# Modulation weights carried by rows of the model dimension, four column sets per transfer

**Profiler page.** How to read it: one execution, slowest core, us unless ns; L and a number is a source line. 1 busy time by engine, 2 the same in 40 slices (tenths; PEclk the granted TensorE clock), 3 DMA queues, 4 the chain that set the end, 5 groups by cost and what they waited for, 6 DMA issues and landing times.

```text
span 1430.8 us, 40032 instructions
## 1 busy us (share of the span) xinstructions
PE 1303.1 (91%) x17444; PEld 823.4 (58%) x17444; DVE 474.6 (33%) x917; ACT 260.6 (18%) x552; POOL 202.7 (14%) x279
## 2 busy tenths in 40 slices
PE   2898989993699999999999999999999999999980
PEld 1696655682365566666556666655566666555640
DVE  0112434476233232332322223233232232332326
ACT  1123433303011111111111111111111111111212
POOL 2205112260101100000011000000100000001003
PEclk9899888995799999999999999999999999999995
DMA  9865166325799999999999999999999999999916
GB/s 330 320 224 175 60 234 237 140 92 192 271 395 423 422 423 423 423 422 423 423 423 422 423 423 421 422 423 423 420 422 423 423 423 422 423 423 422 423 48 220
DMA packets 81998, 497.97 MB, mean 348 GB/s; under 512 B 11972, under 2 KB 15060, under 8 KB 28896
## 3 DMA queue, kind: packets, MB, share of 16 engines
q1 hardware_dynamic: 60336, 437.98, 74.2%
q0 software_dynamic: 13232, 38.78, 7.5%
q10 hardware_dynamic: 8400, 20.82, 3.8%
HBM read 475.20 MB, written 23.25 MB: 348 GB/s over the span
## 4 chain that ended last, share of the span: by engine, by line
PE 88%; DMA 4%; DVE 2%; ACT 1%; issue 1%; POOL 0%; DVEq 0%; ACTq 0%; SPq 0%; POOLq 0%
PE ps L1752 47%; PE ps L1765 16%; PE ps L1770 7%; PE ps L1455 4%; PE ps L1668 3%; PE ps L1417 1%; DMA h_rows<-h_parts 1%; PE ps L1399 1%; DMA ring<-in_ada_w 1%; PE ps L1624 1%; PE ps L1552 1%; PE ps L1739 1%; PE ps L1495 1%; DVE y_got L1350 1%; DMA hm<-in_uq_w 1%
## 5 line engine op out<-in xcount | busy, mean ns | idle before, releaser
L1752 PE MATMUL ps<-ring,xT 128*32 128x256 f32 x9216 | 510.8, 380 | 6.6 <-DVE xT L1289 6.6
L1752 PEld LDWEIGHTS ps<-ring,xT 128*32 128x32 f32 x9216 | 343.8, 110 | 175.8 <-issue 9.5
L1765 PE MATMUL ps<-y_got,aT 128*32 128x512 f32 x2048 | 279.3, 593 | 0.0
L1303 DVE TENSOR_TENSOR raw<-ps,bias_row 128x768 f32<-128x768 f32 x64 | 61.3, 957 | 474.0 <-PE ps L1752 474.0
L1752 PE MATMUL ps<-y_got,xT 128*32 128x256 f32 x3072 | 176.9, 379 | 0.0
L1770 PE MATMUL ps<-y_got,aT 128*32 128x512 f32 x1024 | 168.6, 592 | 0.0
L1765 PEld LDWEIGHTS ps<-y_got,aT 128*32 128x32 f32 x2048 | 98.6, 109 | 96.8 <-issue 52.5
L1752 PEld LDWEIGHTS ps<-y_got,xT 128*32 128x32 f32 x3072 | 115.2, 110 | 53.2
L889 ACT ACTIVATE sig<-glu 128x384 f32<-128x384 f32 x64 | 33.5, 524 | 571.7 <-DVE glu L1306 571.7
L628 POOL COPY cur_idx<-slot_tok 128x3 int32 x32 | 6.0, 187 | 842.1 <-DVE xT L1289 842.1
L632 POOL DMA_INDIRECT x_slots<-h_rows,cur_idx x96 | 92.1, 960 | 46.4 <-POOL cur_idx L628 24.1
(11 more groups left out here) (276 smaller groups left out, 1009.0 us busy)
## 6 DMA issues: line engine op xcount, KB each, us to landing
ring<-in_moe_w SPq DMA_DIRECT2D x192, 1024.0 KB, 7.8
y_got<-in_moe_w SPq DMA_DIRECT2D x192, 1024.0 KB, 7.4
ring<-in_ada_w SPq DMA_DIRECT2D x24, 1024.0 KB, 9.7
y_rows<-y_blk ACTq DMA_DIRECT2D x32, 384.0 KB, 6.7
ring<-in_in_w SPq DMA_DIRECT2D x6, 960.0 KB, 9.4
y_rows<-qabs POOLq DMA_DIRECT2D x15, 384.0 KB, 13.0
latT<-in_cache_lat_t POOLq DMA_DIRECT2D x8, 512.0 KB, 3.7
lat<-in_cache_lat POOLq DMA_DIRECT2D x8, 512.0 KB, 4.5
```

The costliest lines, as they stand in the source:

```text
L1303: nc.vector.tensor_tensor(raw[:, f], gate_up(f), bias_row[:, f, :].unsqueeze(1).to_broadcast([P, NSUB, 2 * P]), ALU.add).then_inc(S["gu_em ...
L1752: ins = nc.tensor.matmul(out.rearrange("p (a n) -> p a n", a=8), xT[:, g, 2 * j + k, :], w[:, k, :, q, :], start=(j == 0 and k == 0), stop ...
L1765: nc.tensor.matmul(main[q * SUB:(q + 1) * SUB, :], a_of(kt0 + k, g), w[:, k, c, :], start=False, stop=(last and k == 1))
```

**Timings so far.**

| | before |
| --- | --- |
| median of 3 runs | 1424.9 us (1424.89 to 1434.28) |
| the profiled execution, its own time | 1432.75 us |
| its span | 1430.8 us |
| TensorE busy, share of the span | 1303.1 us, 91% |
| modulation products (L1399), 192 of them | 28.1 us busy, 28.3 us idle before them, three waits for their weights |
| bytes moved by DMA | 497.97 MB, 348 GB/s over the span |
| transfers of the modulation weights | 24 of 1024 KB |

**Reference program.**

```python
def adaln(c, w_ada, b_ada):                 # c: 9 rows x 1024, w_ada: 1024 x 6144
    mod = (jax.nn.silu(c) @ w_ada + b_ada)[:, None, :]
    return jnp.split(mod, 6, axis=-1)
...
hp = modulate(rms_norm(xp, g_attn_norm[l]), sh_ap, sc_ap)      # h * (1 + scale) + shift
...
xp = xp + gt_ap * (o @ w_out[l])
xp = ffn_sublayer(xp, sh_fp, sc_fp, gt_fp, ...)                # experts
```

**Modification.** A unit of the modulation now holds one row tile `kt` and all four column sets of a group, so that a round needs one unit. It is gathered from four arrays: for every partition four pieces of 512 floats (2 KB each), where before one piece of 2048 floats (8 KB) was read. A slot is given back after each round, where before four were given back together at the fourth round, and four after the eighth. Order and number of the products, their operands and the bytes are the same, as is the layout of the weights in device memory.

```diff
--- before.py
+++ after.py
@@ -367,7 +367,7 @@
     n_all = {w: sum(1 for _, e in jobs if e == w) for w in "va"}
 
     def ada_units(g):
-        return [("ada", 4 * g + j, f) for f in range(2) for j in range(4)]
+        return [("ada", g, kt) for kt in range(KT)]
 
     units = ada_units(0) + [("in", j) for j in range(6)] + ada_units(1) + ada_units(2) + [("out", j) for j in range(4)]
     unit_no = {k: i for i, k in enumerate(units)}
@@ -384,12 +384,12 @@
 
     def used_up(eng, key):
 
-        if key[0] == "ada" and key[2] == 0:
-            eng.wait_ge(S["ada_used"], key[1] // 4 + 1)
-        elif key[0] == "ada" and key[1] < 4:
+        if key[0] == "ada" and key[2] < KT - 1:
+            eng.wait_ge(S["ada_used"], (KT - 1) * key[1] + key[2] + 1)
+        elif key[0] == "ada" and key[1] == 0:
             filled(eng, "mod")
         elif key[0] == "ada":
-            eng.wait_ge(S["mod_extra"], key[1] // 4)
+            eng.wait_ge(S["mod_extra"], key[1])
         else:
             filled(eng, "u" if key[0] == "in" else "o", key[1], NT - 1)
 
@@ -469,7 +469,9 @@
             if n >= SLOTS:
                 used_up(sp, units[n - SLOTS])
             if key[0] == "ada":
-                src, dst = ada_w[key[1], key[2]], ring[:, n % SLOTS, :]
+                cols = slice(512 * (key[2] % 4), 512 * (key[2] % 4) + 512)
+                src = ada_w[4 * key[1]:4 * key[1] + 4, key[2] // 4, :, cols].rearrange("j p n -> p j n")
+                dst = ring[:, n % SLOTS, :].rearrange("p (j n) -> p j n", j=4)
             elif key[0] == "in":
                 src, dst = in_w[key[1]], ring[:, n % SLOTS, 0:KT * IN_COLS]
             else:
@@ -1391,14 +1393,12 @@
 
         def mod_round(g, f, k, out):
 
+            kt = 4 * f + k
+            unit_here(pe, ("ada", g, kt))
+            w = unit(("ada", g, kt)).rearrange("p (j n) -> p j n", j=4)
             for j in range(4):
-                if k == 0:
-                    unit_here(pe, ("ada", 4 * g + j, f))
-            for j in range(4):
-                w = unit(("ada", 4 * g + j, f)).rearrange("p (k n) -> p k n", k=4)
-                ins = nc.tensor.matmul(out[32 * j:32 * j + 32], cs[:, 4 * f + k, :], w[:, k, :], start=(f == 0 and k == 0),
-                                       stop=(f == 1 and k == 3))
-            if (f, k) == (0, 3):
+                ins = nc.tensor.matmul(out[32 * j:32 * j + 32], cs[:, kt, :], w[:, j, :], start=(kt == 0), stop=(kt == KT - 1))
+            if kt < KT - 1:
                 ins.then_inc(S["ada_used"], 1)
             return ins
```

**Outcome.** The edit saved 1.3% of the run time.

| | before | after |
| --- | --- | --- |
| median | 1427.38 us (4 runs, 1424.89 to 1434.28) | 1409.19 us (4 runs, 1407.48 to 1410.75) |
| ratio | | 0.9865, 95% interval 0.9838 to 0.9892 |
| the profiled execution: time, span | 1432.75 us, 1430.8 us | 1410.75 us, 1408.9 us |
| first product of the input projection | 49.58 us | 43.46 us |
| attention, from its first scores to the output projection | 150.34 to 280.24 us | 143.06 to 255.83 us |

The kernel is 1.35% faster, about 18 us by the medians. The profiled execution of before lies near the top of its runs, so the two profiles are 21.9 us apart; the terms are first read from that pair and then sized by the medians of the experiments.

A forecast was written before the change was run, and what follows sets the result against it. Before the experts TensorE was taken to set the pace, at the start the path through x's landing. 1424.9 - 18.2 (waits) - 3 (slow products) - 8 (start) gave about 1396 us, 8 times in 10 between 1385 and 1410.

The forecast's parts named there:

- the right two stages: Ahead of the experts: the attention, where TensorE waits for weights, and the start, where x lands late.
- 18.2 us of waiting: Attention, fifth rounds of groups 1 and 2: waits of 10.11 and 8.07 us for weights both go, all on the chain.
- 3 of slow products: Attention, behind both waits: rounds taking 1.94 us instead of 0.91 and products next to them speed up, 3 us estimated.
- 8 at the start: Start: x lands nearer 15 us than 25.18 beside 2 KB pieces; rounds end about 8 us sooner; called less sure.
- No loss from shorter pieces: Weight transfers: time per byte looks alike for x's and the weights' queues, so smaller pieces should cost nothing.
- the strongest way to slower: Start: 2 KB pieces under 40% of long ones' rate, group 0 some 25 us later, about 1429 us; slower by over 1%: 0.03.

**Why the total was in the range and its terms were not.**

The forecast was 1396 us in a range of 1385 to 1410; measured were 1409.19. It named the right two stages, but took 29 us from them, and 18 came. Forecast were 18.2 us of waiting, 3 of slow products and 8 at the start; measured were 7.0 (in the profile), 4.4 and 6.7 (by the experiments), together 18.1. So nearly the whole miss lies in the first term. That the time is still in the range, by 0.8 us, comes from the width of the range, and is luck as far as the working goes.

**The main cause of the gain** is that a round of the modulation needs one unit of weights instead of four. In the attention of the kernel before TensorE stood 4.94 and 2.03 us for weights whose slots came free one round too late, and then ran at half clock; after the change it never waits for weights there, and the attention takes 112.8 us for 129.9 in the profiles. With long pieces of 8 KB, so that little but this part was left of the change, the kernel took 0.9919 of the time before (11.6 us). With slots still given back four at a time the gain was whole (1409.06 us against 1426.64): the contents of a unit decided, and not the finer return of slots.

**Step that failed: 18.2 us for the two waits.** The forecast took the pieces of 10.11 and 8.07 us in the chain of waits for TensorE's loss. Such a piece runs from the issue of the transfer to its landing, and TensorE, in its own order, still had other work for the first part of it. The idle time in the timeline is the loss: 4.94 and 2.03 us, together 7.0. The page of the kernel before had this number: 28.3 us idle before the modulation products, in three waits, of which the first, at the start of the kernel, is 21.30:

```profile
21.30 5.00 PE L1399 MATMUL ps<-ring,cs 128*32 128x512 f32 x32 [21.30 <-DMA ring<-in_ada_w]
```

That leaves 7.0 us for the two waits of the attention.

**Term that was too small for the profiled execution: 3 us for products slowed behind the waits.** There it was 10.15 us (118.42 us busy for 108.27, the same 788 products), with a granted clock of 0.50 from 186.67 to 198 us. Filling the two gaps of the kernel before with products that add nothing kept the clock at 1.00 and won 4.4 us by the medians (2.0 to 7.0), without any weights arriving sooner. So the clock is shown as the cause of the slow products; their size for the median execution is some 4 us, and the forecast's 3 lies inside that interval. 7.0 and 4.4 together agree with the 11.6 us (6.7 to 16.4) of the attention's part. The Trainium skill, page "TensorE: Matmul & The Clock Gate", section "Part 1: The HAM clock gate", has the same order of things: the throttled state is the default and activity releases it; the clock of 1.00, 0.78 and 0.50 ahead of, in and behind the gap agrees.

**The start: right in its mechanism, a little too large.** 8 us were forecast from x landing earlier beside pieces of 2 KB. x was used at 18.5 us for 25.2 (some 15 were forecast), because from 12 to 17 us its queue got 62% of the two queues' bytes where it had 34%; the rounds ended 6.6 us and the input projection started 6.1 us sooner. With the new units for the first group alone the kernel took 0.9953 of the time before (6.7 us); with pieces of 8 KB x was used at 25 us again and all but 0.8 us of the start's gain was gone.

**No loss from shorter pieces: nearly right.** The forecast took this from a like time per byte of x's queue and the weights'. In the kernel after, while the weights' queue ran alone, it moved 386 GB/s with pieces of 2 KB (21.3 to 27.5 us) and 422 with those of the input projection, which are 7.5 KB long (36 to 43.4 us; the rate is the last number of this window):

```profile
DMA packets 1206, 2.39 MB, mean 386 GB/s; under 512 B 37, under 2 KB 37, under 8 KB 1206
36.00:43.40 7.40, 1.12 (x4) 0.72 (x4) 5.32 (x10) 2.52 (x5) 0.00 (x0) 0.55 1.02 422
```

That is some 9% less, and far from the rate under 40% that the forecast named as the strongest way to slower. The time from issue to landing says nothing of the pieces here: its median for these weights was 9.7 us before and 7.2 after, but 10.2 with the same short pieces and slots given back in fours, and 7.0 with long pieces. One loss was not foreseen: the store ahead of the experts took 21.32 us for 18.88. The time from the output projection to the experts was 93.2 and 92.7 us in the two kernels with short pieces in all groups, and 89.8 to 90.9 in the kernel before and the three variants with long pieces in the second and third group. What makes the difference stays open.

**What to carry to other kernels.**

When a pipeline is fed through a ring, cut the units so that one step consumes one unit; then the last units of a group have several steps to arrive. In this kernel, with eight units to a group and six slots, it then made no difference whether slots came back one by one or in fours (1409.19 and 1409.06 us). Read the loss of a wait from the engine's idle time, not from the length of the transfer in the chain, and add the products that run at the lower clock behind the gap. Where two queues share the engines, as x's and the weights' do here, the one with longer packets takes the larger share: shorter packets for what can wait let what is urgent land sooner.

**What the runs showed of the hardware.**

- A gap of TensorE of 2.0 us was followed by the low clock as one of 4.9 us was, in the kernel before:

```profile
231.00:237.40 6.40, 6.39 (x56) 4.84 (x52) 2.76 (x9) 3.46 (x12) 1.86 (x5) 1.00 0.92 356
237.40:239.40 2.00, 0.00 (x0) 0.01 (x1) 1.89 (x6) 0.00 (x0) 0.00 (x0) 0.93 1.04 434
239.40:243.00 3.60, 3.58 (x13) 1.49 (x14) 0.16 (x1) 0.00 (x0) 0.00 (x0) 0.50 1.02 419
```

  In the run with only the first group's units changed, products behind a gap of 2.30 us were slow until 180.8 us, 3.7 us in all, and behind one of 2.25 us for about 9: what a gap costs differs much at nearly the same length.
- The kernels without these gaps are also steadier: the runs spread over 3 us in the changed kernel (four runs), 4 with long pieces (seven), 3 with slots given back in fours (four) and 5 with the gaps filled (twelve), but over 15 in the kernel before (sixteen) and 11 with only the first group's units changed (ten). The time of a run goes with its mean granted clock: of the sixteen, the six fastest (1419.3 to 1424.5 us) had 0.957 to 0.962 and the six slowest (1428.2 to 1434.0 us) 0.950 to 0.954. The runs without a profile give the clock as a mean only, so that the low clock of each lay behind these gaps is likely, but not shown.
